# First choice ahead of the scaling, gains between the first gathers, rotary swap by ScalarE, in a two-layer encoder with retrieval

## What was changed

Four things. In `project` the rotary loop no longer copies the bank to an SBUF tile from which VectorE swaps the 32-row blocks; ScalarE copies the bank in four pieces of 32 rows straight into swapped places, and VectorE reads the bank itself for the cosine product. The high and low parts of x are no longer stored and loaded back; `merge` turns and splits x again. In the jobs ahead of the first row, the scores of side 0 are made in the middle of side 1's query products. In `retrieve` VectorE makes the first choice ahead of scaling tiles 1 to 3, and GpSimd multiplies those tiles by gamma ahead of gathers 4, 8 and 12 of the first unit rather than ahead of all gathers.

```diff
 # project: ScalarE
                         ring.wait_used(act, s)
-                        act.wait_ge(raw_used[s], 1)
-                        act.sem_inc(raw_used[s], -1)
-                        nc.scalar.activation(raw[:, s, :], banks[s][:, :], ACT.Copy).then_inc(raw_made, 1)
-                        act.wait_ge(raw_made, 1)
-                        act.sem_inc(raw_made, -1)
-                        act.sem_inc(raw_full[s], 1)
-                        act.sem_inc(raw_in[s], 1)
+                        act.wait_ge(halves_used[s], 1)
+                        act.sem_inc(halves_used[s], -1)
+                        for q in range(4):
+                            nc.scalar.activation(halves[32 * q:32 * q + 32, s, :], banks[s][32 * (q ^ 1):32 * (q ^ 1) + 32, :],
+                                                 ACT.Copy).then_inc(halves_in[s], 1)
                         ring.round_unit(act, s)
...
-                act.dma_start(x_split_d[0], x_hi.bitcast(F32)).then_inc(x_kept, 16)
-                act.dma_start(x_split_d[1], x_lo.bitcast(F32)).then_inc(x_kept, 16)
...
 # project: TensorE
                 with pe.Fori(0, N_ROPE // 2):
                     for s in range(2):
+                        bank_read(s)
                         tile(s)
-                    for s in range(2):
-
-                        pe.wait_ge(raw_full[s], 1)
-                        pe.sem_inc(raw_full[s], -1)
+                for s in range(2):
+                    bank_read(s)
...
 # project: VectorE
-                        for q in range(4):
-                            nc.vector.tensor_copy(halves[32 * q:32 * q + 32, :],
-                                                  raw[32 * (q ^ 1):32 * (q ^ 1) + 32, s, :]).then_inc(rope_step[s], 1)
-                        nc.vector.tensor_tensor(straight[:, :], raw[:, s, :], cosT[:, :],
+                        dve.wait_ge(halves_in[s], 4)
+                        dve.sem_inc(halves_in[s], -4)
+                        nc.vector.tensor_tensor(straight[:, :], banks[s][:, :], cosT[:, :],
                                                 ALU.mult).then_inc(rope_step[s], 1)
...
 # merge: TensorE
+                turn_pe(pe)
+                pe.wait_ge(x_split, 2 * NT)
...
-                            if k == 2:
-                                pe.wait_ge(x_back, 32)
...
 # merge: ScalarE
-                ring.round_unit(act, 0)
-
-                act.dma_start(x_hi[:, :, :].bitcast(F32), x_split_d[0]).then_inc(x_back, 16)
-                act.dma_start(x_lo[:, :, :].bitcast(F32), x_split_d[1]).then_inc(x_back, 16)
+                split_act(act, lambda: ring.round_unit(act, 0))
                 ring.round_unit(act, 1)
...
 # retrieve: GpSimd
-                for t in range(1, NT):
-                    pool.wait_ge(scaled, t)
-                    nc.gpsimd.tensor_tensor(x[:, t, :], x[:, t, :], gb1[:, 0, :], ALU.mult).then_inc(gained, 1)
                 for unit in range(UNITS):
                     pool.wait_ge(chosen, unit + 1)
                     for k in range(TOPK):
+                        if unit == 0 and k in (4, 8, 12):
+
+                            t = k // 4
+                            pool.wait_ge(scaled, t)
+                            nc.gpsimd.tensor_tensor(x[:, t, :], x[:, t, :], gb1[:, 0, :], ALU.mult).then_inc(gained, 1)
                         fetch(unit * TOPK + k)
...
 # retrieve: VectorE
+                for _ in choose(0, 0):
+                    pass
                 for t in range(1, NT):
                     dve.wait_ge(rstd_done, t + 1)
                     scale(t).then_inc(scaled, 1)
-                for _ in choose(0, 0):
-                    pass
                 for t in range(1, NT):
                     dve.wait_ge(gained, t)
                     nc.vector.tensor_tensor(x[:, t, :], x[:, t, :], gb1[:, 1, :], ALU.add).then_inc(x1_ready, 1)
...
 # retrieve: TensorE
-                    for s in range(2):
-                        for c in range(DC):
-                            project_chunk(job, s, c)
-                    for s in range(2):
-                        score(job, s)
+
+                    for c in range(DC):
+                        project_chunk(job, 0, c)
+                    for c in range(DC):
+                        project_chunk(job, 1, c)
+                        if c == DC // 2 - 1:
+                            score(job, 0)
+                    score(job, 1)
```

More of the change, by code:

```diff
@@ L69, in build @@
     ext_d = nc.dram_tensor("bias_row", (L * BH, EXT), F32, kind="Internal").ap()
-    x_split_d = nc.dram_tensor("x_split", (2, P, DC, T), F32, kind="Internal").ap()
     kv_d = nc.dram_tensor("memory_kv", (L, P, 2, UNIT), F32, kind="Internal").ap()
@@ L190, in build @@
             rel_sb = tmp("rel_sb", [L * BH, 2 * CLIP + 1])
-            tmp("below_stores", [P, 44 * 256])
+            tmp("below_stores", [P, 42 * 256])
             kv_sb = tmp("kv_sb", [P, L, 2, UNIT])
@@ L371, in build @@
                     mv = att("mv", [P, MEM // P, MH * P])
-                    project(nc, layer, layer_sem, kv_stored, s_ext, banks, y_hi, y_lo, x_split_d, kv_d, cosT, sinT,
+                    project(nc, layer, layer_sem, kv_stored, s_ext, banks, y_hi, y_lo, kv_d, cosT, sinT,
                             w_proj, projT, va, va_mid, vb, mkT, mv, ring, turn_and_split, unit_products)
@@ L376, in build @@
                            y_hi, y_lo)
-                merge(nc, layer, layer_sem, banks, x, y_hi, y_lo, x_split_d, w_merge, bgate, ln1, gb1, moments1, rstd1, stats1, var_eps1,
+                merge(nc, layer, layer_sem, banks, x, y_hi, y_lo, w_merge, bgate, ln1, gb1, moments1, rstd1, stats1, var_eps1,
                       minus_half, stats_of,
@@ L560, in part, with project @@
         return self.hi[:, s, lo:hi], self.lo[:, s, lo:hi]
-def project(nc, layer, layer_sem, kv_stored, rows_stored, banks, y_hi, y_lo, x_split_d, kv_d, cosT, sinT,
+def project(nc, layer, layer_sem, kv_stored, rows_stored, banks, y_hi, y_lo, kv_d, cosT, sinT,
             w_proj, projT, va, va_mid, vb, mkT, mv, ring, turn_and_split, unit_products):
@@ L567, in project @@
         raw_w = ctx.enter_context(nc.sbuf_tensor(f"raw_w{layer}", [P, 2, UNIT], F32))
-        raw = ctx.enter_context(nc.sbuf_tensor(f"raw{layer}", [P, 2, T], F32))
+        halves = ctx.enter_context(nc.sbuf_tensor(f"halves{layer}", [P, 2, T], F32))
         straight = ctx.enter_context(nc.sbuf_tensor(f"straight{layer}", [P, T], F32))
         crossed = ctx.enter_context(nc.sbuf_tensor(f"crossed{layer}", [P, T], F32))
-        halves = ctx.enter_context(nc.sbuf_tensor(f"halves{layer}", [P, T], F32))
         x_hi, x_lo = y_hi[:, 0:DC, :], y_lo[:, 0:DC, :]
@@ L577, in project @@
         proj_free = [layer_sem(f"proj_free{s}") for s in range(2)]
[L578 to L581, removed]
+        bank_out = [layer_sem(f"rope_bank_out{s}") for s in range(2)]
+        halves_in = [layer_sem(f"halves_in{s}") for s in range(2)]
+        halves_used = [layer_sem(f"halves_used{s}") for s in range(2)]
         rope_step = [layer_sem(f"rope_step{s}") for s in range(2)]
-        kv_in, x_kept = layer_sem("kv_in"), layer_sem("x_kept")
+        kv_in = layer_sem("kv_in")
         v_full = layer_sem("v_full")
@@ L608, in _ @@
                 sp.wait_ge(kv_in, 32)
-                sp.wait_ge(x_kept, 32)
             @block.tensor
@@ L616, in tile, with bank_read @@
                                                        for c in range(DC)], True, True).then_inc(ring.used[s], 1)
+                def bank_read(s):
+                    pe.wait_ge(bank_out[s], 1)
+                    pe.sem_inc(bank_out[s], -1)
                 turn_pe(pe)
@@ L667, in _ @@
                     act.sem_inc(proj_free[s], 1)
-                    act.sem_inc(raw_used[s], 1)
+                    act.sem_inc(halves_used[s], 1)
                 split_act(act, lambda: ring.round_unit(act, 0))
                 ring.round_unit(act, 1)
-                act.wait_ge(x_split, 2 * NT)
-                act.dma_start(x_split_d[0], x_hi.bitcast(F32)).then_inc(x_kept, 16)
-                act.dma_start(x_split_d[1], x_lo.bitcast(F32)).then_inc(x_kept, 16)
                 with act.Fori(0, N_ROPE // 2):
@@ L700, in _ @@
             def _(dve):
+                for s in range(2):
+                    dve.sem_inc(bank_out[s], 1)
                 split_dve(dve)
@@ L703, in _ @@
                     for s in range(2):
-                        dve.wait_ge(raw_in[s], 1)
-                        dve.sem_inc(raw_in[s], -1)
-                        for q in range(4):
-                            nc.vector.tensor_copy(halves[32 * q:32 * q + 32, :],
-                                                  raw[32 * (q ^ 1):32 * (q ^ 1) + 32, s, :]).then_inc(rope_step[s], 1)
-                        nc.vector.tensor_tensor(straight[:, :], raw[:, s, :], cosT[:, :],
+                        dve.wait_ge(halves_in[s], 4)
+                        dve.sem_inc(halves_in[s], -4)
```

(19 more changed lines are left out.)

## What the kernel has to compute

```python
def rope(t, positions):
    ...
    t1, t2 = tf[..., :half], tf[..., half:]
    return jnp.concatenate([t1 * cos - t2 * sin, t2 * cos + t1 * sin], axis=-1).astype(t.dtype)
...
def peer_ffn(x, w_query, sub_keys, u_tab, v_tab):
    ...
        qh = (xb @ w_query).reshape(t, PEER_HEADS, 2, PEER_HALF)
        sc = jnp.einsum('thpc,hpkc->thpk', qh, sub_keys).astype(jnp.float32)
        top_s, top_i = lax.top_k(sc, PEER_TOPK)
        ...
        u = jnp.take(u_tab, experts, axis=0)
        v = jnp.take(v_tab, experts, axis=0)
        h = jax.nn.gelu(jnp.einsum('thkd,td->thk', u, xb))
        return jnp.einsum('thk,thkd->td', gates * h, v)
...
    merged = (gates[:, :, 0] * (ya @ w_br_a)
              + gates[:, :, 1] * (yb @ w_br_b)
              + gates[:, :, 2] * (ym @ w_br_m))
    x = layer_norm(ALPHA * x + merged @ w_out, ln1_g, ln1_b)
    x = layer_norm(ALPHA * x + peer_ffn(x, w_query, sub_keys, u_tab, v_tab), ln2_g, ln2_b)
```

## Where the time went without the edit

| what | value |
|---|---|
| time, median of 3 runs | 3966.98 us (3965.98 to 3967.88) |
| the profiled execution's own time | 3963.91 us |
| its span | 3962.1 us |
| TensorE busy | 3313.4 us, 84% |
| VectorE busy | 2529.3 us, 64% |
| ScalarE busy | 842.6 us, 21% |
| GpSimd busy | 1702.3 us, 43% |
| gather queue, share of the 16 DMA engines | 65.8% |
| from 760 to 860 us: TensorE busy, DMA share | 98.05 of 100 us, 1.00 |
| from 1000 to 1900 us: TensorE busy, DMA share | 692.46 of 900 us, 1.01 |
| rotary pairs of layer 0 begin on TensorE at | 96.58, 109.43, 122.24, 135.06 us |
| first gather of layer 0 issued at | 668.14 us |
| TensorE adds the first row of layer 0 at | 691.56 us |

### Profiler output for the unedited kernel

How to read it: one execution, slowest core, us unless ns; L and a number is a source line. 1 busy time by engine, 2 the same in 40 slices (tenths; PEclk the granted TensorE clock), 3 DMA queues, 4 the chain that set the end, 5 groups by cost and what they waited for, 6 DMA issues and landing times. The chain is left out here.

```text
span 3962.1 us, 37296 instructions
## 1 busy us (share of the span) xinstructions
PE 3313.4 (84%) x11120; PEld 1843.7 (47%) x11120; DVE 2529.3 (64%) x6590; ACT 842.6 (21%) x2372; POOL 1702.3 (43%) x1323
## 2 busy tenths in 40 slices
PE   8987998999877777877779789979998777777776
PEld 5775886444332333333358568844443333333332
DVE  4445325777777777777661732287677777778775
ACT  2245221111111111111122632211111111111111
POOL 1433444444544445444424434434444444444442
PEclk9999999999999999899999999989998999998998
DMA  7222224999999999999932232279999999999997
GB/s 274 86 92 87 95 94 173 392 409 412 421 421 421 421 410 420 417 405 418 421 137 90 69 114 93 92 301 401 407 421 421 421 421 410 421 416 416 410 421 298
DMA packets 194978, 1235.72 MB, mean 312 GB/s; under 512 B 20705, under 2 KB 26865, under 8 KB 61825
## 3 DMA queue, kind: packets, MB, share of 16 engines
q0 software_dynamic: 147456, 1073.81, 65.8%
q1 hardware_dynamic: 43856, 135.90, 9.9%
q10 hardware_dynamic: 3504, 24.12, 1.6%
HBM read 1220.34 MB, written 17.87 MB: 313 GB/s over the span
## 5 line engine op out<-in xcount | busy, mean ns | idle before, releaser
L1287 POOL DMA_INDIRECT uv_ring<-uv_tab,idx_all x1024 | 1211.0, 1183 | 1422.0 <-PE psum L1574 1316.0
L1404 DVE CUSTOM_DVE_ANT_0 uv_ring<-uv_ring,x 128x1024 f32<-128x1024 f32 x1024 | 1234.2, 1223 | 580.4 <-DMA uv_ring<-uv_tab,idx_all 579.9
L1573 PE MATMUL psum<-uv_ring,diag 128*128 128x512 f32 x2048 | 1143.8, 642 | 455.3 <-ACT diag L1535 454.8
L1574 PE MATMUL psum<-uv_ring,diag 128*128 128x512 f32 x2048 | 1108.6, 624 | 0.0
L1573 PEld LDWEIGHTS psum<-uv_ring,diag 128*128 128x128 f32 x2048 | 394.8, 202 | 1032.3 <-ACT diag L1535 625.1
L1574 PEld LDWEIGHTS psum<-uv_ring,diag 128*128 128x128 f32 x2048 | 413.3, 202 | 536.5 <-issue 536.5
L1535 ACT ACTIVATE diag<-ident,weight 128x128 f32<-128x128 f32 x1024 | 341.4, 392 | 508.4 <-DVE weight L1421 257.8
L1527 ACT ACTIVATE th<-z_in 128x4 f32<-128x4 f32 (+1 forms) x262 | 53.4, 204 | 1552.5 <-DVE z_in L1409 1552.4
L547 POOL TENSOR_TENSOR w_lo<-raw_mw,w_hi 128x1024 fp32r<-128x1024 f32 x96 | 229.9, 2395 | 331.8 <-POOLq L546 331.8
L1553 PE MATMUL psum<-xT,wq 128*128 128x512 f32 (+2 forms) x576 | 247.8, 547 | 13.1 <-DMA wq<-w_q 11.6
L1130 DVE TENSOR_TENSOR part<-psum,gate 128x512 f32<-128x512 f32 x48 | 33.2, 692 | 324.1 <-DVEq L1129 324.1
(11 more groups left out here) (202 smaller groups left out, 3592.5 us busy)
## 6 DMA issues: line engine op xcount, KB each, us to landing
raw_mw<-w_merge SPq DMA_DIRECT2D x96, 512.0 KB, 3.3
raw_w<-w_proj SPq DMA_DIRECT2D x56, 512.0 KB, 3.3
wq<-w_q SPq DMA_DIRECT2D x36, 576.0 KB, 7.9
uv_ring<-uv_tab,idx_all POOLq DMA_INDIRECT x1024, 16.9
wm<-w_mem SPq DMA_DIRECT2D x4, 2048.0 KB, 22.2
bias_rows<-bias_row ACTq DMA_DIRECT2D x1, 5120.0 KB, 21.1
x_split<-y_hi ACTq DMA_DIRECT2D x2, 2048.0 KB, 8.8
x_split<-y_lo ACTq DMA_DIRECT2D x2, 2048.0 KB, 14.5
```

The source lines that it names most:

```text
L1287: nc.gpsimd.indirect_dma_start(ring[:, slot, :], None, uv_rows, bass.IndirectOffsetOnAxis(ap=idx_all[:, unit, k:k + 1], axis=0)).then_inc( ...
L1404: done = mark(nc.vector.tensor_tensor_reduce(u, u, tokens, 1.0, 0.0, ALU.mult, ALU.add, z[:, g % 2, k:k + 1]))
L1573: pe.matmul(acc(tile, 0), d, v[:, 0:512], start=False, stop=last)
L1574: pe.matmul(acc(tile, 1), d, v[:, 512:1024], start=False, stop=last).then_inc(row_free, 1)
```

## Expected

Each of three changed stages was taken as bounded by another chain. Per layer, 15 us lost in retrieval less 6 in rotary and 2.5 in merge gave 6.5 us slower, 13 us for two layers: 3980 us, range 3962 to 3997.

## Timing with the edit

The kernel now needs 0.72% more time.

The changed kernel took 3994.35 us, the median of four runs (3992.14 to 3999.3), against 3967.43 us for the kernel before (3965.98 to 3968.67): a ratio of 1.0072, 95% interval 1.0061 to 1.0084. It is 27 us slower. The two profiled spans are 3962.1 and 3990.4 us, so the two traces hold 28.3 us of difference to explain.

What follows compares the result with a forecast made beforehand.

Steps and rivals of the forecast that it cites:

- The retrieval: Start of retrieval: first gather 4 us earlier, but the third gamma product behind 12 gather issues; net 15 us lost per layer.
- The terms inside it: Retrieval: tiles 1 to 3 done 18 us later, TensorE's rows 17.5 us later plus 1 us for clock; 3.54 us wait removed.
- The merge: Start of merge: turning x again fits TensorE's idle time, ending a 2.85 us wait for loaded parts; 2.5 us saved per layer.
- The rotary loop: Rotary loop in project: ring slots come round in 11.5 us, not 12.8, despite four 0.51 us copies; 6 us saved per layer.
- The way to the other side: Retrieval: rows in hand give back most of the delay, time about 3950 us; chance of faster by over 0.2%: 0.16.

## Review

### Why the prediction was right in direction and short in size

The prediction said 13 us slower, 3980 us in a range of 3962 to 3997 us; 27 us slower was measured, 3994.35 us, within that range. By layer it had three terms.

**The retrieval: forecast 15 us lost per layer; the traces have 14.6 and 12.1 us.** The prediction held that the last gamma product would stand behind twelve gather issues and hold up TensorE's first row. The main cause of the measured slowdown, as the two traces have it (no run isolates it), is just that: GpSimd multiplies tiles 1, 2 and 3 by gamma only behind 4, 8 and 12 gather issues. In layer 0 tile 3 was ready at 688.8 us instead of 671.2 us; by an estimate from the timelines some 16 us of that delay are the gather issues, and some 3 us the choice that now stands ahead of the scaling. The third batch of query products needs it, and TensorE adds no gathered row ahead of those products. Its first row moved from 691.56 to 712.81 us. The gathers that were issued early filled the 12 slots and then stood still: GpSimd waited 27.38 us for the first free slot. GpSimd takes its instructions in the order of the program, as the timeline shows: the second and third gamma start at 677.01 and 685.23 us, each behind four more issues, although all scaled tiles had been ready since 665.5 us. The Trainium skill ("PSUM — Partial Sum Buffer", section "Engine vs sequencer instructions") says that the queues of ScalarE, VectorE and GpSimd are strict FIFO; the trace agrees.

The terms inside it: measured from the start of the stage (644.48 us before, 643.37 us after), tile 3 was done 18.7 us later, where 18 had been forecast. The first row was 22.4 us later, where about 18.5 had been forecast. From the start of the third batch to the first row it took 21.3 us rather than 17.4 us. Its first 24 matmuls took 13.53 us (0.56 us each), where before 32 took 14.00 us (0.44 us each). Timeline of the kernel before:

```profile
674.16 14.00 PE L1553 MATMUL psum<-xT,wq 128*128 128x512 f32 x32 [0.79 <-ACT xT L1502]
```

That is about 3.0 us of slower matmuls behind a longer idle time; TensorE's granted clock was 0.69 from 641 to 712 us, and 0.83 from 641 to 691 us before. One microsecond had been allowed for it. A further 0.69 us was idle time ahead of the last scores, as only side 1's are left to follow the copy of their queries.

Then 6.7 us came back in the first five rows (18.7 us from first to fifth before, 12.0 us after), where 3.5 us had been forecast. The wait of 3.54 us for the next query weights is gone, and with it the slow matmuls behind it: four products had taken 3.78 us there and took 1.88 us now, and the matmuls of the next row had taken 1.2 us more than they do now. The first row came 3.9 us later than forecast and 3.2 us more than forecast came back, so that the retrieval term met its number is in part luck.

Two things moved at the wait for weights: the scores of side 0 are made earlier, and the gathers had long landed and did not share the DMA engines with the weights. Before, the load was issued at 689.08 us and took 7.9 us; after, it was issued at 706.00 us, between the two scores, and took 3.4 us; the products that need it start at 714.52 us. By an estimate from these, either alone would have removed nearly all of the wait: at 7.9 us the early load is there at 713.9 us; and a load issued only behind the last scores, as the other half's was at 711.28 us, is there at 714.7 us if it takes 3.4 us. No run separates them.

**The merge: forecast 2.5 us saved per layer; 2.1 and 2.4 us measured.** The saving is right in size, but its reason was only half right. The prediction took the 2.85 us that the first gate product waited in the kernel before (layer 0) for a wait for the parts of x loaded back. The later of those two loads was issued at 366.57 us and took 14.4 us, so it was there at 381.0 us. TensorE went on only at 386.43 us, behind the weights of that product: their load was issued at 370.22 us, while the parts of x filled the DMA engines (98% of them from 369 to 372 us), and took 11.0 us where such loads take 3.3 us in the median. ScalarE rounded them and GpSimd made their remainder until 386.16 us. DMA issues of the kernel before from 369 to 372 us, then its timeline:

```profile
raw_mw<-w_merge SPq DMA_DIRECT2D x1, 512.0 KB, 11.0
```

```profile
382.57 1.06 ACT L536 ACTIVATE w_hi<-raw_mw 128x1024 fp32r<-128x1024 f32 x1
383.81 2.35 POOL L547 TENSOR_TENSOR w_lo<-raw_mw,w_hi 128x1024 fp32r<-128x1024 f32 x1 [11.24 <-POOLq L546]
```

So the parts of x cost their time by delaying the weights. Timeline of the changed kernel, TensorE at the start of that stage:

```profile
363.28 4.49 PE L137 MATMUL psum<-ident,x 128*128 128x128 f32 x32 [1.78 <-PEq L777]
371.89 0.77 PE L160 MATMUL psum<-y_hi,w_hi 128*128 128x512 f32 x1 [4.12 <-PEq L555]
397.06 0.47 PE L160 MATMUL psum<-x_hi,w_hi 128*128 128x512 f32 x1 [0.61 <-PEq L555]
```

The turning fits ahead of the first weights, as the prediction said. The first product starts 0.9 us later relative to the attention's end, and no gate product waits until 397 us.

**The rotary loop: forecast 6 us saved per layer. This is the step that failed.** The prediction held that each slot of the weights' ring would come round in 11.5 us instead of 12.8 us, so 1.3 us less per pair over five pairs, with 0.51 us for each copy. Timeline of the changed kernel, copies by ScalarE, then the starts of two pairs and of the first tile behind the loop:

```profile
107.88 2.43 ACT L677 ACTIVATE halves<-psum 32x512 f32<-32x512 f32 x4 [1.93 <-ACTq L675]
```

```profile
121.10 0.47 PE L160 MATMUL psum<-y_hi 128*128 128x512 f32 x1 [1.11 <-PEq L555]
133.38 0.47 PE L160 MATMUL psum<-y_hi 128*128 128x512 f32 x1 [1.09 <-PEq L555]
149.39 0.77 PE L160 MATMUL psum<-y_hi 128*128 128x512 f32 x1 [4.79 <-PEq L555]
```

The pairs start 12.3 us apart (121.10 to 133.38) and not 11.5. The four copies take 2.43 us, 0.61 each, where 0.51 had been assumed; that is 0.4 us of the 0.8 us. The other half has no single term: the slot's way round is 5.7 us of products, 2.43 of copies, 1.06 of rounding and 2.40 of the remainder, with 0.7 us between them. So the saving is 0.5 us per pair. The larger miss is at the loop's exit, which the prediction did not look at. TensorE waits there for both banks, and a bank is now free only when VectorE has read it behind ScalarE's four copies. Timeline of the changed kernel, VectorE at its last bank, and of the kernel before, TensorE's first tile behind the loop:

```profile
147.37 0.69 DVE L703 TENSOR_TENSOR straight<-psum,cosT 128x512 f32<-128x512 f32 x1 [1.44 <-DVEq L702]
147.98 0.68 DVE L705 TENSOR_TENSOR crossed<-halves,sinT 128x512 f32<-128x512 f32 x1
```

```profile
148.03 0.47 PE L161 MATMUL psum<-y_hi 128*128 128x512 f32 x1 [1.80 <-PEq L556]
```

VectorE's reads of the last bank and of its swapped copy ran until 148.7 us, and TensorE went on at 149.39 us after 4.79 us of idle time; before, at 148.03 us after 1.80 us.

And its clock had fallen by then. Stretch of the changed kernel from that start to 155.4 us (length, busy time with instruction counts of TensorE, its weight loads, VectorE, ScalarE and GpSimd, granted clock, DMA share, GB/s):

```profile
149.39:155.40 6.01, 6.01 (x15) 4.75 (x16) 2.04 (x1) 0.00 (x0) 1.49 (x1) 0.55 0.28 89
```

TensorE is busy all the time at a granted clock of 0.55, close to 1.2 of 2.4 GHz, and does 15 matmuls. In the kernel before it did 29 in the 6.62 us from 148.03 us on at a clock of 1.00, that is 26 in 6.01 us. The 11 missing ones are 2.5 us. So the stage that was to gain 6 us lost. In layer 0 the four steps from pair to pair gained 2.2 us, the exit lost 3.0 us and the slow matmuls 2.5 us, and the first scores of the attention start 3.9 us later. In layer 1 the steps gained 0.6 us, the exit lost 3.1 us and 2.4 us more went behind it: 5.1 us are lost by the end of its attention. In layer 0 2.9 us came back in the attention, where the changed kernel had a granted clock of 1.00 from 266 to 304 us, and the kernel before 0.90 from 262 to 300 us. The change does not touch the instructions there, so that looks like chance and not like a merit of the change; no run tests it.

Taken together, forecast -6 -2.5 +15 = +6.5 us per layer; the traces have +1.0 -2.1 +14.6 = +13.5 and +5.1 -2.4 +12.1 = +14.8 us. The first term is all that comes ahead of the merge. It missed by 7.0 and 11.1 us; the retrieval came out 0.4 and 2.9 us better than forecast.

**The way to the other side** was that rows already gathered would give the delay back and leave the kernel faster. It did not happen: with TensorE busy 39 of 40 us behind the first rows there was no idle time to win back, and from the fifth row on 1 us came back in layer 0, from the second on 3.3 us in layer 1.

### What to carry to other kernels

The time between the first gathers is not free on the engine that issues them: an issue costs 0.94 us and 0.30 us of spacing here, more where VectorE works beside it, and whatever stands behind twelve of them is some 16 us late. Starting gathers early is worth only as much as their consumer can start early; if the consumer waits for what was put behind the gathers, the ring fills and stops. When a wait is moved from inside a loop to another engine's later step, look at the loop's exit too, where every slot is waited for at once. Price the slow matmuls behind the idle time and not the idle time alone: here 4.79 us of it were followed by 2.5 us lost at the lower clock. And a wait at a stage's start can be for weights that landed late because another load filled the DMA engines: the landing times of both tell which.

### What the runs showed of the hardware

ScalarE's copies of 32 partitions cost no less than full ones. Four copies of 32x512 from PSUM took 2.43 us in one run of instructions, 0.61 us each, while copies of 128x512 took 0.60 us alone and 0.51 us each in a row of four. Most gather issues took 0.94 us. Those that began with VectorE at a beta took longer: 1.96 us each at 671.30 and 679.52 us in the changed kernel, and 1.85 and 1.75 us for the first two of the kernel before (668.14 and 670.30 us), with VectorE adding betas from 667.75 to 671.24 us. The cause is not shown.

Timeline of the changed kernel, VectorE in the rotary loop:

```profile
117.91 0.68 DVE L705 TENSOR_TENSOR crossed<-halves,sinT 128x512 f32<-128x512 f32 x1
118.94 2.44 DVE L710 TENSOR_TENSOR projT<-straight,crossed 128x512 f32 x1 [0.34 <-DVEq L708]
```

Two VectorE products of one size took 0.68 and 2.44 us. The long one starts while GpSimd is at its subtraction of weights (118.42 to 120.82 us). It stood ahead of no wait of TensorE's here, as the bank had already been released. The Trainium skill ("SBUF — State Buffer", section "SBUF: two separate sides") says that a VectorE instruction with two SBUF inputs and a GpSimd instruction that reads SBUF share a pair of ports, and that the one that starts first has it for the whole instruction. The trace agrees in that the long one, which started second, ends at 121.4 us, 0.56 us behind GpSimd's end.
